# All twelve transposes of an expert issued in one run behind the first half matrix

### What is the reference?

```python
D_MODEL, SEQ = 1024, 1024
N_EXPERTS, TOP_K, EXPERT_FF, MOE_BLOCK = 32, 2, 512, 128
...
    def expert_block(args):
        xb, e = args
        hb = jax.nn.silu(xb @ w_gate[e]) * (xb @ w_up[e])
        return hb @ w_down[e]

    out = lax.map(expert_block, (buf.reshape(n_blk, MOE_BLOCK, dm), blk_e)).reshape(rows, dm)
    y = jax.ops.segment_sum(out[dest] * cw_s[:, None].astype(out.dtype), tok_s, num_segments=t)
    return y.reshape(bsz, seq, dm)
```

### What was edited?

From expert 1 on, the eight transposes of the next expert's input rows are issued right behind the four of the hidden rows, between half 0 and half 1, and the wait for the gathered rows moves there with them. In the first expert, which has no hidden rows to transpose, the eight stand together behind half 1. Counts, operands and banks stay as they were.

```diff
                 if not first:
                     pe.wait_ge(e_hb, e)
                     hidden_T().then_inc(e_hps, 1)
+                    pe.wait_ge(e_x[1 - b], has)
+                    for h in range(2):
+                        rows_T(1 - b, h).then_inc(e_xps, 1)
                 pe.wait_ge(e_lo, nth(e, 1))
                 first_half(0, 1, b)
-                pe.wait_ge(e_x[1 - b], has)
-                rows_T(1 - b, 0).then_inc(e_xps, 1)
+                if first:
+                    pe.wait_ge(e_x[1 - b], has)
+                    for h in range(2):
+                        rows_T(1 - b, h).then_inc(e_xps, 1)
                 pe.wait_ge(e_lo, nth(e, 2))
                 first_half(1, 2, b)
-                rows_T(1 - b, 1).then_inc(e_xps, 1)
                 pe.wait_ge(e_lo, nth(e, 3))
                 first_half(1, 3, b)
```

### Where does the old version spend its time?

How to read it: one execution, slowest core, us unless ns; L and a number is a source line. 1 busy time by engine, 2 the same in 40 slices (tenths; PEclk the granted TensorE clock), 3 DMA queues, 4 the chain that set the end, 5 groups by cost and what they waited for, 6 DMA issues and landing times.

```text
span 1119.4 us, 13702 instructions
## 1 busy us (share of the span) xinstructions
PE 1015.4 (91%) x4680; PEld 752.5 (67%) x4680; DVE 824.1 (74%) x983; ACT 635.6 (57%) x768; POOL 257.8 (23%) x257
## 2 busy tenths in 40 slices
PE   5999999999997999848999999999999999999930
PEld 3444755555555788736888888888888888888820
DVE  3243747568787466558898998999899898998935
ACT  3021733334434433336788787887878888787810
POOL 4000004223320222211223232243333232332000
PEclk9999999999998999968999999999999999999975
DMA  7702020000004000367999999999999999999838
GB/s 226 229 12 76 1 76 0 1 1 1 1 1 165 24 38 39 126 229 251 376 372 388 374 388 384 389 391 379 398 377 381 386 374 390 384 390 380 338 139 328
DMA packets 62689, 257.53 MB, mean 230 GB/s; under 512 B 20472, under 2 KB 22536, under 8 KB 38080
## 3 DMA queue, kind: packets, MB, share of 16 engines
q1 hardware_dynamic: 50960, 235.36, 55.2%
q0 software_dynamic: 9360, 17.03, 4.2%
q10 hardware_dynamic: 2336, 4.72, 1.1%
HBM read 248.98 MB, written 25.17 MB: 245 GB/s over the span
## 4 chain that ended last, share of the span: by engine, by line
PE 60%; DMA 4%; DVE 1%; ACT 1%; issue 1%; POOL 0%; SPq 0%; POOLq 0%; ACTq 0%
PE bank L1888 32%; PE bank L1898 16%; PE bank L1851 7%; DMA ring<-assignment_rows 3%; PE bank L1878 3%; PE bank L1910 1%; PE bank L1800 1%; DMA xn_scratch<-zG 1%; PE bank L1789 1%; DMA hT<-xn_scratch,idx 0%; DMA assignment_rows<-zA,asg 0%; DVE late L1570 0%; POOL zG L640 0%; DVE w_lo L1377 0%; SPq L535 0%
## 5 line engine op out<-in xcount | busy, mean ns | idle before, releaser
L1377 DVE TENSOR_TENSOR w_lo<-ring,w_hi 128x2048 fp32r<-128x2048 f32 x192 | 436.8, 2288 | 49.0 <-ACT w_hi L924 47.8
L924 ACT CAST w_hi<-ring 128x2048 fp32r<-128x2048 f32 x192 | 367.3, 1914 | 102.1 <-DMA ring<-in_moe_w_up_dram 50.2
L1888 PE MATMUL bank<-w_hi,x_hi 128*128 128x512 f32 x512 | 210.7, 412 | 6.1 <-DVE w_lo L1377 4.7
L1888 PE MATMUL bank<-w_hi,x_lo 128*128 128x512 f32 x512 | 202.6, 396 | 0.0
L1888 PE MATMUL bank<-w_lo,x_hi 128*128 128x512 f32 x512 | 201.5, 394 | 0.0
L1611 PE MATMUL bank<-ring,hT 128*128 128x512 f32 (+1 forms) x384 | 142.8, 529 | 1.0 <-ACT zAV L741 1.0
L1611 PEld LDWEIGHTS bank<-ring,hT 128*128 128x128 f32 x384 | 71.7, 190 | 63.2 <-issue 55.8
L1888 PEld LDWEIGHTS bank<-w_hi,x_hi 128*128 128x128 f32 x512 | 97.4, 190 | 24.3 <-issue 5.1
L1888 PEld LDWEIGHTS bank<-w_hi,x_lo 128*128 128x128 f32 x512 | 97.1, 190 | 22.0
L1888 PEld LDWEIGHTS bank<-w_lo,x_hi 128*128 128x128 f32 x512 | 97.6, 191 | 18.0
L1603 PE MATMUL bank<-hT,ring 128*128 128x512 f32 x192 | 82.9, 593 | 2.5 <-DVE hT L1031 2.5
(11 more groups left out here) (296 smaller groups left out, 1410.2 us busy)
## 6 DMA issues: line engine op xcount, KB each, us to landing
ring<-in_moe_w_gate_dram SPq DMA_DIRECT2D x64, 1024.0 KB, 7.5
ring<-in_moe_w_up_dram SPq DMA_DIRECT2D x64, 1024.0 KB, 7.4
ring<-in_moe_w_down_dram SPq DMA_DIRECT2D x64, 1024.0 KB, 7.3
late<-in_x_dram SPq DMA_DIRECT2D x16, 512.0 KB, 7.8
ring<-assignment_rows SPq DMA_DIRECT2D x16, 512.0 KB, 6.0
ring<-in_w_in_dram SPq DMA_DIRECT2D x3, 2048.0 KB, 12.7
ring<-in_w_out_dram SPq DMA_DIRECT2D x2, 2048.0 KB, 8.2
out_dram<-late ACTq DMA_DIRECT2D x8, 512.0 KB, 6.4
```

The source lines that it names most:

```text
L924: nc.scalar.copy(w_hi[m][:, :], raw[m]).then_inc(e_hi, 1)
L1377: V.tensor_tensor(w_lo[m][:, :], raw[m], w_hi[m][:, :].bitcast(F32), ALU.subtract).then_inc(e_lo, 1)
L1888: last = M(bank[bk][:, :], l[b][:, xk], w[j][:, wk], start=(kk == 0 and n == 0), stop=(kk == KD - 1 and n == 2))
```

### How long did it take before?

| what | before |
|---|---|
| time, median of 3 runs | 1120.33 us |
| profiled execution, its own time | 1121.14 us |
| profiled execution, span | 1119.4 us |
| PE (TensorE matmul) busy | 1015.4 us, 91% |
| DVE (VectorE) busy | 824.1 us, 74% |
| ACT (ScalarE) busy | 635.6 us, 57% |
| POOL (GpSimd) busy | 257.8 us, 23% |
| DMA | 257.53 MB, mean 230 GB/s |
| chain that ended last | PE 60%, DMA 4%, DVE 1%, ACT 1% |

### What did the forecast say?

TensorE was taken to bound the kernel; two meeting places fewer at 0.05 us in 31 experts gave 3.1 us at most, about 2 us counted, so 1118.3 us was predicted, with a range of 1113.5 to 1123.5 us.

### Did it help?

Run time went down by 0.63%.

The changed kernel takes 1114.77 us (median of five runs, 1110.83 to 1115.30) against 1120.33 us for the kernel before (1119.11 to 1123.21). The medians differ by 5.6 us. The ratio over all runs is 0.9937 with a 95% interval of 0.9915 to 0.9959, that is 4.6 to 9.5 us: faster by 0.6%. The time lies inside the range, but about 2 us of gain was forecast, and that lies outside the interval.

What follows compares the result with a forecast made beforehand.

Steps and rivals of the forecast that it cites:

- What bounds the kernel in the loop: While the experts run, TensorE alone is the chain, busy all 100 us of a stretch; one expert takes about 17.77 us.
- what it can save on the path is only what a change between matmuls and transposes costs: On TensorE's path, moving eight transposes removes no instruction; two of three meeting places go in 31 experts, 3.1 us at most.
- Price of one place where the two kinds meet: On TensorE, each place where transposes and matmuls meet costs 0.05 us: 12 matmuls behind a group take 2.77, not 2.72 us.
- The pitch of a transpose: On TensorE, transposes look pitch-bound at about 0.11 us each, alone or in a run.
- The pitch of 5.44 / 24 = 0.227 us: On TensorE, a down half's 24 matmuls were said to give this pitch, and the 12 of half 0 too.
- the lead stays: Off the path, half 1's place comes free 0.9 us later, half 2's 0.45 us; their next use moves by the same amounts.
- Gathered rows: Off the path, the next expert's rows were asked for an expert earlier and should be there; no cost.
- The other side: Earlier gather delays weight loads; half 1's w_lo loses its 1.9 us lead; stalls give 1126 us; slower by over 0.3%: 0.15.

### Why the size was missed

**The main cause.** (The low parts of the weights are `w_lo`; the six half matrices of an expert are halves 0 to 5, of which 4 and 5 are the down matrix.) Most of the 5.6 us comes from the first expert. There the second four transposes of expert 1's rows move ahead of a half matrix, so VectorE makes the first low-part weights of expert 1 2.4 us earlier, counted from the first input transposes. TensorE's wait for them falls from 4.7 us to 2.2 us, and it comes back at a granted clock of 1.00 instead of 0.50, so that the next 12 matmuls take 3.01 us instead of 5.46 us. With only that part of the change the kernel took 1117.24 us against 1121.34 us, 4.1 us less; with only the part in the loop it took 1119.26 us, 2.1 us less.

**What bounds the kernel in the loop: right.** TensorE was said to be the chain there. From the first down product to the last pass neither kernel's trace has a wait of TensorE, and an expert takes 17.69 us instead of 17.77 us.

**The step that failed: "what it can save on the path is only what a change between matmuls and transposes costs", summed over 31 experts.** What the moved transposes set free at the start was left out of the sum and so put at nothing. The diff moves the first expert's transposes too, and between the first expert and the second TensorE waits for another engine; from there to the last pass it never does. The page of the profile before had shown the wait: TensorE's 4.7 us for `w_lo` ahead of the gate and up matmuls, and a granted clock of 8 tenths in the slice around it. The term was 5.2 us in the profiled executions (2.5 us of wait, 2.45 us of clock, 0.2 us in the transposes behind, which ran at the low clock too), and 4.1 us by the medians with this part of the change alone.

**The clock.** The Trainium skill, "TensorE: Matmul & The Clock Gate", section "Why this matters for your kernels", advises against idle gaps of TensorE between bursts of matmuls, because the array comes back at its lower clock. The trace agrees for the longer gap: behind 4.7 us of wait the granted clock of a stretch is 0.50 (1.2 GHz), behind 2.2 us it is 1.00 (2.4 GHz). With VectorE's small operations moved instead and the transposes left alone the wait was 2.2 us too, the clock stayed at 1.00, and the kernel took 1118.89 us against 1121.34 us. What the low clock costs is not the same each time: in the kernel with nine places for transposes the wait was 4.75 us, and the 12 matmuls behind it took 4.40 us and not 5.46 us. So the gain at the start hangs on the wait, not on the grouping.

**The gain in the loop: about the right size, the wrong reason.** "Price of one place where the two kinds meet", two places fewer in 31 experts, 3.1 us at most and about 2 us counted: measured were 2.4 us in 30 experts. But with nine places instead of three an expert still took 17.77 us, and with three places only three matmuls apart it took 17.69 us. What costs is a tail: behind transposes about ten matmuls run at a pitch of about 0.231 us instead of 0.227 us. With nine places nearly all matmuls of halves 1 to 3 stand in such a tail, and with three places twelve matmuls apart most of them do already; with the groups close together or joined, one tail is left. The sum came out by luck: in both kernels compared a group has at least twelve matmuls behind it, so one place and one whole tail cost the same there. The pitch of a transpose is 0.11 us alone or in a run, as was said. The pitch of 5.44 / 24 = 0.227 us was rightly read, but those 24 matmuls are both halves of the down matrix, twelve each, and not one.

**Off the path: "the lead stays" failed, without a cost.** Gathered rows were there, and no wait of TensorE came in the loop. But the low parts of the weights were ready less early. From the end of `w_lo` for half 0 to the first matmul of that half the two traces have 2.5 us before and 1.2 us after in the mean of the loop, and at the least 1.5 us and 0.2 us. The 18th expert has both of these least leads. Its `w_lo` on VectorE and its first matmul on TensorE before, 799.78 - (795.97 + 2.28) = 1.53 us apart:

```profile
795.97 2.28 DVE L1377 TENSOR_TENSOR w_lo<-ring,w_hi 128x2048 fp32r<-128x2048 f32 x1
799.78 0.39 PE L1888 MATMUL bank<-w_hi,x_hi 128*128 128x512 f32 x1
```

and after, 792.58 - (790.11 + 2.28) = 0.19 us apart:

```profile
790.11 2.28 DVE L1377 TENSOR_TENSOR w_lo<-ring,w_hi 128x2048 fp32r<-128x2048 f32 x1
792.58 0.40 PE L1888 MATMUL bank<-w_hi,x_hi 128*128 128x512 f32 x1
```

With the loop's part of the change alone that mean lead was 1.6 us, with the first expert's part alone 2.3 us, so the loss belongs to the loop. ScalarE's waits for loads of weights in the stretch from 560 to 1050 us grew from 87 us to 92 us. What takes the lead is not shown.

**The other side: half of it came, the stalls did not.** The forecast had GpSimd's gather start some 5 us earlier, next to its scatter, half 1's low part lose its lead, and stalls of 0.2 us in each expert. The gather starts 10.5 us into an expert instead of 12.2 us, right behind the scatter, and GpSimd's busy time grew from 257.8 us to 316.3 us. The lead for half 1 fell only from 2.4 us to 2.0 us in the mean, half 0 came closest, and no expert lost the 0.2 us. But 0.2 us is all that was left of the least lead, so a further cut of TensorE's time in the loop could meet this wait.

### What carries over to other kernels?

When a diff moves work in a loop and in a first pass written out ahead of it, add up the first pass by itself: there engines can still wait for each other, and a wait there can be worth more than the whole steady loop. Price a wait of TensorE with the matmuls behind it, not by its own length alone; here 2.5 us less of waiting brought another 2.45 us of clock. A forecast that work off the path keeps its lead needs the lead read again afterwards, even where no wait appears. Before a difference of pitch is called a price for each switch, vary the number of switches: here six more cost nothing.

### What did the runs show of the hardware that was not expected?

- Behind a group of transposes about ten matmuls of 512 columns run at 0.231 us each and the next at 0.227 us, at a granted clock of 1.00 all along: in the changed kernel the second matmul behind the twelve transposes starts at 814.55 us, the twelfth at 816.86 us and the 34th at 821.84 us, (816.86 - 814.55) / 10 = 0.231 us and (821.84 - 816.86) / 22 = 0.226 us. The same slower pitch stands behind a short wait: after the 2.15 us of idle in the kernel with the small operations moved, eleven matmuls start from 513.57 us to 515.88 us: (515.88 - 513.57) / 10 = 0.231 us. What in the chip does it stays open.
- One transpose alone between matmuls costs no more than its share of a group: three matmuls and a transpose take 0.80 us, four times that is 3.20 us, as is 2.76 + 0.44 us for twelve matmuls and a group of four. The Trainium skill, "TensorE: Matmul & The Clock Gate", section "Part 4: PE-mode transpose", gives about 275 ns for one transpose of 128 x 128 bf16 in a kernel; the traces have 270 to 272 ns for most in float32 at the full clock, but successive ones start 0.11 us apart, and it is this pitch that is paid.
